# Token transposes ahead of the modulation blocks, modulation in place on two engines, and the last expert pair placed by halves

## Chip, cores and metric

The kernel runs on one core of a Trainium2 chip. The metric is the device time of one execution in microseconds (us), as the median of several runs. Five engines work side by side and meet at semaphores: TensorE (PE, matrix products, results in eight PSUM banks), VectorE (DVE), ScalarE (ACT), GpSimd (POOL) and SyncE (SP, which issues most of the weight loads). Sixteen DMA engines move data between HBM and SBUF.

## What is computed

One step of a two-layer trunk for 128 context tokens and 256 latent tokens of width 1024, all in float32. Layer 0 mixes windowed attention with a gated recurrence, layer 1 is latent attention; each is followed by a mixture of 32 experts, two per token. Every sub-layer begins with a norm whose result is scaled and shifted by vectors that come from a conditioning vector through large weights (`mod_w`, 1024 x 6144 per layer). Cut to what the change touches:

```python
def adaln_input(x, w, shift, scale):
    return rms_norm(x, w) * (1 + scale) + shift
...
for l in range(DEPTH):                                  # DEPTH = 2
    mc = jnp.split(jax.nn.silu(c_ctx) @ mod_w[l] + mod_b[l], 6, axis=-1)
    ms = [m[:, None, :] for m in jnp.split(jax.nn.silu(c) @ mod_w[l] + mod_b[l], 6, axis=-1)]
    hc = adaln_input(ctx, norm1_w[l], mc[0], mc[1])
    hs = adaln_input(lat, norm1_w[l], ms[0], ms[1])
    # mixer of the layer: the first thing it does is  h @ even_w_in  (layer 0)
    ctx = ctx + mc[2] * oc
    lat = lat + ms[2] * os_
    hc = adaln_input(ctx, norm2_w[l], mc[3], mc[4])
    hs = adaln_input(lat, norm2_w[l], ms[3], ms[4])
    ctx = ctx + mc[5] * hier_moe(hc, ...)
    lat = lat + ms[5] * hier_moe(hs, ...)
y_prompt = rms_norm(ctx, final_norm_w)
y_sample = rms_norm(lat, final_norm_w)
```

In `hier_moe` each expert computes `silu(x @ w_gate) * (x @ w_up)`, is weighted by the token's share, and goes through `w_down`.

## The kernel before

The program is written by hand, engine by engine. Each engine has its own function with its own order of instructions; nothing is scheduled by a tool. What has to agree between the engines is the table `matmul_jobs()` (L88): the list of all results that TensorE leaves in PSUM, in TensorE's order. Job number n lands in bank n mod 8, and TensorE may start it when the engine that drains job n - 8 has done so (`emptied`).

**Start.** The 384 tokens are three tiles of 128 (`NT`). ScalarE computes the three norm factors (`norm`, L1444), VectorE multiplies the tokens by them (`normalised`, L1773), and TensorE turns each tile by eight 128 x 128 transposes (`transposed`, L902) so that features lie on partitions; ScalarE and VectorE copy the halves into `hT` (`to_features`, L1452, L1778). Beside that run the modulation vectors of layer 0. They come in blocks of 512 columns, 24 in all (`MODS`); blocks 0 and 1 are the shift and 2 and 3 the scale of the first norm. `modulation(m)` on TensorE (L929) multiplies a block of 2 MB by the two conditioning vectors, VectorE adds the bias (L2153), TensorE turns the row (`turned`, L917) and VectorE copies it into columns of `MODC` (L2127). After block 3 VectorE forms (1 + scale) * norm weight (L2132), and 16 instructions at L2183 scale and shift `hT` in place, eight feature chunks times context and latent. Then `feed` releases TensorE for the first projection block (`win`, L899).

Two constants set the order of this: `MOD_FIRST = 4` blocks go ahead of the projection, and `MOD_EARLY = 3` of them ahead of the token transposes. The loops stand at L1325 and L1332 on TensorE and at L2168 and L2176 on VectorE, with the turn of the norm weights (job `norms`, L1328) between the early blocks and the tokens.

Weights come through three ring slots of 2 MB. SP issues the loads in order (`load`, L616): a load into a slot that was used before waits for the last reader of what lies there, and behind each modulation block SP issues the block's bias (`load_bias`, L625), which for block m waits until VectorE has drained block m - 2 (`modrow_ready`). The order on SP at the start is block 0 (slot 2), block 1 (slot 0), block 2 (slot 1), block 3 (slot 2), projection block (slot 0), next projection block (slot 1), block 4 (slot 2). POOL begins its small loads (tables, router weights, the lower bounds of the forget gates) when the first projection block is there (L757).

**Experts.** Tokens are gathered for two experts at a time, 16 pairs per layer. On TensorE a pair is `gate_up(i)` (L1222), the transposes of the next pair's tokens (`turn`), the transpose of the activation (`turn_act`, L1251) and the down product into banks 5 and 6 (`down`, L1258), two halves of 512 columns. VectorE weighs the two halves and copies them (`copy_y`, L2028); POOL scatters the first 14 pairs to HBM. The last two pairs stay on the chip, pair 14 in `YS` and pair 15 in `YLAST`: `place` (L1278) multiplies them by one-hot matrices `HOT`, so that their rows are added at the right tokens. For each token tile it makes four products of 512 columns, two halves times two pairs, into the two banks that `token_banks` names (L598). Between the last `down` and `place` stands a branch on whether an expert got more tokens than fit (`every_expert`, L1291, on VectorE L2085); it isn't taken here, and every engine jumps over its body.

VectorE then adds, per token tile, the scattered results that came back from HBM (`combine`, L2070, two instructions of 1024 columns at L2074) and the two banks (`add_placed`, L2076, L2081). After layer 1 ScalarE makes the norm of the finished tile and VectorE the last multiply (`final`, L2477, L2480), and SP stores the tile. The order of that end is written out in the last lines of VectorE's function: add tile 0, combine 1, final 0, add 1, combine 2, final 1, add 2, final 2.

## Time and profile before

| | |
|---|---|
| runs of the kernel | 1084.61, 1084.93 and 1089.51 us; median 1084.93 |
| the profiled execution | 1082.99 us; its span, first to last instruction, 1081.2 us |
| busy: PE, DVE, ACT, POOL | 947.9 us (88%), 432.4 (40%), 241.1 (22%), 107.0 (10%) |
| moved by DMA | 320.85 MB, mean 297 GB/s |
| chain that ended last | PE 64%, DMA 16%, DVE 9%, SP's queue 6%, ACT 4%, no visible wait 2% |

The chain follows the work back from the last instruction, at each step to what released it. Its 64% of PE is dense products, its 16% of DMA above all the weights of the experts. A busy share says little of what one stage is worth; for a change in one place the order of time around that place counts, and the wait that ends last there.

### The profile page before, as it was taken

How to read it: one execution, taken by the hardware profiler on the slowest of the kernel's cores; microseconds unless marked ns; L12 is line 12 of the kernel's file. 1: busy time of each engine (PE TensorE's matmuls, PEld its weight loads, DVE VectorE, ACT ScalarE, POOL GpSimd, SP SyncE). 2: the span in 40 equal slices, each digit the busy share in tenths (PEclk: the TensorE clock that was granted, in tenths of full speed). 3: DMA queues.
4: the chain of work that ended last, by engine and by line, in shares of the span. 5: the costliest groups of instructions: out<-in, count | busy, mean ns of one | idle time of the engine just before them, and what ended most of it. 6: DMA issues, size and time to landing. Idle time of an engine off the chain costs nothing.

```text
span 1081.2 us, 15145 instructions
## 1 busy us (share of the span) xinstructions
PE 947.9 (88%) x6262; PEld 500.2 (46%) x6262; DVE 432.4 (40%) x927; ACT 241.1 (22%) x525; POOL 107.0 (10%) x131
## 2 busy tenths in 40 slices
PE   3799999889996999978897989998997999888885
PEld 2566475467455333333343645666465333333332
DVE  0416675676335232221236223556134333212226
ACT  2144344243022100000003123445031011000002
POOL 0500000110000111111101120000002111111100
PEclk8799999999897999998999899999997999998998
DMA  9945373498747999999997182225957999999992
GB/s 355 293 157 195 117 283 129 154 337 315 326 175 274 390 421 425 424 426 425 424 403 292 56 283 78 83 88 223 382 201 286 403 425 424 425 425 426 425 395 105
DMA packets 86986, 320.85 MB, mean 297 GB/s; under 512 B 10348, under 2 KB 13948, under 8 KB 64129
## 3 DMA queue, kind: packets, MB, share of 16 engines
q1 hardware_dynamic: 71440, 288.86, 67.2%
q0 software_dynamic: 13696, 26.14, 7.3%
q10 hardware_dynamic: 1776, 4.81, 1.1%
q8 instruction: 53, 0.87, 0.3%
q14 instruction: 21, 0.16, 0.0%
HBM read 312.95 MB, written 26.53 MB: 314 GB/s over the span
## 4 chain that ended last, share of the span: by engine, by line
PE 64%; DMA 16%; DVE 9%; SPq 6%; ACT 4%; issue 2%; ACTq 0%; DVEq 0%; POOLq 0%
PE bank L899 28%; PE bank L1234 14%; DMA ARENA<-in_moe_w_up 10%; PE bank L1266 6%; SPq L674 4%; DMA ARENA<-in_moe_w_down 3%; PE bank L939 3%; PE bank L1219 2%; DMA ARENA<-in_mod_w 2%; PE bank L1128 1%; PE bank L1100 1%; PE bank L1067 1%; PE bank L907 1%; DVE X L2074 1%; SPq L677 1%
## 5 line engine op out<-in xcount | busy, mean ns | idle before, releaser
L1234 PE MATMUL bank<-ARENA 128*64 128x512 f32 x936 | 223.9, 634 | 33.2 <-DMA ARENA<-in_moe_w_up 31.6
L899 PE MATMUL bank<-ARENA,hT 128*128 128x512 f32 (+3 forms) x480 | 189.8, 556 | 1.8 <-DVE hT L1787 1.8
L1234 PEld LDWEIGHTS bank<-ARENA 128*64 128x64 f32 x936 | 75.6, 146 | 177.9 <-issue 175.5
L899 PEld LDWEIGHTS bank<-ARENA,hT 128*128 128x128 f32 x480 | 92.8, 196 | 91.2 <-issue 78.0
L1266 PE MATMUL bank<-ARENA 128*64 128x512 f32 x512 | 116.9, 598 | 15.1 <-ACT ARENA L1576 15.1
L2020 DVE TENSOR_TENSOR ARENA<-bank,ARENA 128x256 f32<-128x256 f32 x32 | 13.6, 425 | 239.1 <-ACT ARENA L1566 239.1
L1566 ACT ACTIVATE ARENA<-bank 128x256 f32<-128x256 f32 x32 | 12.3, 384 | 368.6 <-PE bank L1234 347.1
L801 POOL DMA_INDIRECT ARENA<-h_dram,ARENA x32 | 35.6, 1111 | 498.6 <-DVE ARENA L2005 285.1
L2035 DVE SCALAR_TENSOR_TENSOR GATE<-bank,ARENA,GATE 128x512 f32<-128x512 f32 x60 | 42.3, 747 | 81.0 <-PE bank L1266 77.5
L939 PE MATMUL bank<-ARENA,cond 128*32 128x128 f32 x1536 | 54.9, 303 | 17.5 <-DMA ARENA<-in_mod_w 17.5
L899 PE MATMUL bank<-hT,ARENA 128*128 128x384 f32 x192 | 65.0, 501 | 5.4 <-DVE hT L2183 5.4
L1266 PEld LDWEIGHTS bank<-ARENA 128*64 128x64 f32 x512 | 33.9, 136 | 76.1 <-issue 54.8
L899 PE MATMUL bank<-ARENA 128*128 128x384 f32 (+3 forms) x192 | 58.0, 531 | 3.1 <-DVE ARENA L2440 2.1
L939 PEld LDWEIGHTS bank<-ARENA,cond 128*32 128x32 f32 x1536 | 47.0, 122 | 23.5 <-issue 16.8
L899 PEld LDWEIGHTS bank<-hT,ARENA 128*128 128x128 f32 x192 | 37.3, 196 | 31.7 <-DVE hT L2183 5.5
L1219 PEld LDWEIGHTS bank<-ident,ARENA 128*128 128x128 f32 x256 | 31.7, 195 | 29.9 <-issue 23.5
L1448 ACT ACTIVATE ARENA<-X 128x1024 f32<-128x1024 f32 x15 | 15.8, 1055 | 123.7 <-DVEq L1897 84.2
L899 PEld LDWEIGHTS bank<-ARENA 128*128 128x128 f32 (+1 forms) x192 | 28.8, 172 | 31.5 <-issue 17.4
L1219 PE MATMUL bank<-ident,ARENA 128*128 128x128 f32 x256 | 38.2, 294 | 4.6 <-DMA ARENA<-h_dram,ARENA 4.6
L806 POOL DMA_INDIRECT y_dram<-GATE,ARENA x28 | 28.0, 1000 | 137.5 <-DVE GATE L2035 132.3
L2024 DVE SCALAR_TENSOR_TENSOR GATE<-GATE,ARENA 128x1024 f32<-128x1024 f32 x32 | 40.9, 1277 | 0.1
L1803 DVE TENSOR_REDUCE smallp<-bank 128x1 f32<-128x384 f32 (+2 forms) x68 | 32.7, 481 | 12.1 <-PE bank L1071 11.5
(303 smaller groups left out, 983.7 us busy)
## 6 DMA issues: line engine op xcount, KB each, us to landing
ARENA<-in_moe_w_down SPq DMA_DIRECT2D x32, 2048.0 KB, 31.0
ARENA<-in_moe_w_gate SPq DMA_DIRECT2D x26, 2048.0 KB, 30.4
ARENA<-in_moe_w_up SPq DMA_DIRECT2D x26, 2048.0 KB, 34.0
ARENA<-in_mod_w SPq DMA_DIRECT2D x24, 2048.0 KB, 10.7
ARENA<-in_even_w_in SPq DMA_DIRECT2D x6, 2048.0 KB, 8.5
ARENA<-in_moe_w_gate SPq DMA_DIRECT2D x8, 1024.0 KB, 11.2
ARENA<-in_moe_w_up SPq DMA_DIRECT2D x8, 1024.0 KB, 14.1
y_dram<-ARENA POOLq DMA_DIRECT2D x2, 3072.0 KB, 15.4
```

The costliest lines, as they stand in the source:

```text
L674: sp.dma_start(gu[:, :, g, lo - first:hi - first], src).then_inc(landed, 16)
L801: pool.indirect_dma_start(XG, None, h2_dram, bass.IndirectOffsetOnAxis(ap=IDX[:, i:i + 1], axis=0), bounds_check=TOK - 1, oob_is_err=False ...
L806: pool.indirect_dma_start(y_dram[layer].rearrange("j t d -> (j t) d"), bass.IndirectOffsetOnAxis(ap=PUT[:, i:i + 1], axis=0), YS, None, bo ...
L899: last = nc.tensor.matmul(out, lhs(c), rhs(c), start=(c == 0), stop=(c == chunks - 1))
L939: last = nc.tensor.matmul(out[32 * j:32 * j + 32, 0:P], cond[:, c, :], w[:, c, j * P:(j + 1) * P], start=(c == 0), stop=(c == DC - 1))
L1219: last = nc.tensor.transpose(banks[c // 4][:, (c % 4) * P:(c % 4 + 1) * P], XG[:, c::DC], ident[:])
L1234: last = nc.tensor.matmul(banks[2 + i % 2][64 * e:64 * e + 64, :], XGT[:, c, 64 * e:64 * e + 64], ahead[:, e, :, c, :] if i == SETS and c ...
L1266: last = nc.tensor.matmul(banks[5 + n][64 * e:64 * e + 64, :], ACTT[:, c, 64 * e:64 * e + 64], w[:, e, c, n * 512:(n + 1) * 512], start=(c ...
L1448: link(nc.scalar.activation(MIX[:, t, :], X[:, t, :], ACT.Square, scale=D ** -0.5, accum_out=small[:, t:t + 1]))
L1803: link(v.tensor_reduce(out=sp_[:, 16 + i:20:len(share)], in_=b[:, 0:len(hs) * nk].rearrange("p (h k) -> p h k", k=nk), axis=AX, op=ALU.max))
L2024: v.scalar_tensor_tensor(out=GS, in0=GATE[:, 1, 1, :], scalar=LATENT[:, i:i + 1], in1=GATE[:, 1, 0, :], op0=ALU.mult, op1=ALU.add).then_in ...
L2035: ins = v.scalar_tensor_tensor(out=y[:, cs], in0=banks[5 + n][:, :], scalar=SHARE[:, i:i + 1], in1=GS[:, cs], op0=ALU.mult, op1=ALU.mult)
```

## The change

At the start only block 0 is left ahead of the token transposes. The norm weights are turned after the tokens. VectorE normalises the tokens after the drain of block 0. The scale columns are formed per block (four chunks after block 2, four after block 3), and the in-place scaling of `hT` is split: VectorE does chunks 0 to 3 before it drains block 3, and chunks 6 and 7 after; ScalarE does chunks 4 and 5.

At the end of each layer's experts, the first half of the last pair's down product has a semaphore of its own (`y_half`), and VectorE copies it while the second half is computed (`copy_last`). One product of `place` in layer 0 and two in layer 1, those of pair 14 whose banks are free, are made before the last down product. `place` then goes half by half. In layer 1 the bank pairs of the token tiles change. In the last lines the two adds of the next tile go ahead of each final multiply. In the branch that isn't taken, early products are closed and made anew.

```diff
-MOD_EARLY = 3
+MOD_EARLY = 1
...
         def token_banks(layer, t):
 
-            first = number[("hT", 1, t, 0)] if layer == 0 else 2 * t
+            if layer:
+                return ((0, 1), (2, 7), (3, 4))[t]
+            first = number[("hT", 1, t, 0)]
             return [(first + n) % BANKS for n in range(2)]
+
+        def placed_early(layer):
+
+            free = [(t, n, b) for t in range(NT) for n, b in enumerate(token_banks(layer, t)) if b in (0, 1, 2, 7)]
+            return free[0:1 + layer]
...
                             if g:
+                                place_first(layer, placed_early(layer)[1:])
                                 pe.wait_ge(pair_up_in[i % SETS], 16 * parts_of(layer, i))
...
+                        if i == PAIRS - 1 and n == 0:
+                            last.then_inc(y_half, 1)
                     last.then_inc(y_filled, 1)
...
                     if i + 1 < PAIRS:
                         turn(i + 1)
+                    else:
+                        place_first(layer, placed_early(layer)[0:1])
                     turn_act(i)
                     down(i)
 
+            def place_first(layer, places, opens=True):
+
+                pe.wait_ge(hot_ready, layer + 1)
+                pe.wait_ge(y_copied, PAIRS * (layer + 1) - 1)
+                for t, n, b in places:
+                    nc.tensor.matmul(banks[b][:, :], HOT[:, 0, t * P:(t + 1) * P], YS[:, n * 512:(n + 1) * 512],
+                                     start=opens, stop=not opens)
+
             def place(layer):
 
-                B = PAIRS * layer
-                pe.wait_ge(hot_ready, layer + 1)
+                early = placed_early(layer)
                 for t in range(NT):
-                    for k in range(LAST):
-                        for n, b in enumerate(token_banks(layer, t)):
-                            pe.wait_ge(y_copied, B + PAIRS if k or b in (5, 6) else B + PAIRS - 1)
-                            y = (YS, YLAST)[k][:, n * 512:(n + 1) * 512]
-                            last = nc.tensor.matmul(banks[b][:, :], HOT[:, k, t * P:(t + 1) * P], y,
-                                                    start=(k == 0), stop=(k == LAST - 1))
+                    for n, b in enumerate(token_banks(layer, t)):
+                        if (t, n, b) not in early:
+                            if b in (5, 6):
+                                pe.wait_ge(last_copied, 2 * layer + b - 4)
+                            place_first(layer, [(t, n, b)])
+                        pe.wait_ge(last_copied, 2 * layer + n + 1)
+                        last = nc.tensor.matmul(banks[b][:, :], HOT[:, 1, t * P:(t + 1) * P], YLAST[:, n * 512:(n + 1) * 512],
+                                                start=False, stop=True)
                     last.then_inc(placed, 1)
...
             for t in range(NT):
                 to_features("hT", 0, t)
+            emptied_now(act, ("hT", 0, 2, 1))
+            act.wait_ge(start_scales, 2)
+            for c in (4, 5):
+                for g, ts in enumerate((slice(0, P), slice(P, TOK))):
+                    ins = nc.scalar.activation(hT[:, c, ts], hT[:, c, ts], ACT.Identity, scale=MODC[:, 0, 1, c, g:g + 1],
+                                               bias=MODC[:, 0, 0, c, g:g + 1])
+            ins.then_inc(start_by_scalar, 1)
...
+                def copy_last():
+
+                    for n, ready in enumerate((y_half, y_filled)):
+                        dve.wait_ge(ready, (B + PAIRS if n else layer + 1))
+                        cs = slice(n * 512, (n + 1) * 512)
+                        v.scalar_tensor_tensor(out=YLAST[:, cs], in0=banks[5 + n][:, :], scalar=SHARE[:, PAIRS - 1:PAIRS], in1=GS[:, cs],
+                                               op0=ALU.mult, op1=ALU.mult).then_inc(last_copied, 1)
+                    dve.wait_ge(last_copied, 2 * layer + 2)
+                    dve.sem_inc(y_copied, 1)
...
-            for c in range(DC):
-                for g, ts in enumerate((slice(0, P), slice(P, TOK))):
-                    ins = v.tensor_scalar(hT[:, c, ts], hT[:, c, ts], MODC[:, 0, 1, c, g:g + 1], MODC[:, 0, 0, c, g:g + 1],
-                                          ALU.mult, ALU.add)
-            feed(ins)
+            modulated_in_place(range(4))
+            drained(3)
+            turned(3)
+            feed(modulated_in_place((6, 7)))
...
             add_placed(1, 0)
             combine(1, 1)
+            add_placed(1, 1)
             dve.wait_ge(final_in, 16)
             final(0)
-            add_placed(1, 1)
             combine(1, 2)
+            add_placed(1, 2)
             final(1)
-            add_placed(1, 2)
             final(2)
```

TensorE's row at the start of the program, before. L939 is a modulation block, L920 the turn of a block's row, L1328 the norm weights, L907 the token transposes:

```order
L939 MATMUL bank<-ARENA,cond 32x128 [waits weight_in2,ident_in,cond_ready]
L939 MATMUL bank<-ARENA,cond 32x128 x31
L920 MATMUL bank<-ident,ARENA 128x128 [waits modrow_ready]
L939 MATMUL bank<-ARENA,cond 32x128 [waits weight_in0]
...
L920 MATMUL bank<-ident,ARENA 128x128 [waits modrow_ready]
L939 MATMUL bank<-ARENA,cond 32x128 [waits weight_in1]
...
L1328 MATMUL bank<-ident,ARENA 128x32 [waits norm_weights_in]
L907 MATMUL bank<-ident,ARENA 128x128 [waits input_for_tensor]
L907 MATMUL bank<-ident,ARENA 128x128 x7
```

The same place now (L950 a block, L931 a block's turn, L1358 the norm weights, L918 the token transposes, L910 the first projection):

```order
L950 MATMUL bank<-ARENA,cond 32x128 [waits weight_in2,ident_in,cond_ready]
L950 MATMUL bank<-ARENA,cond 32x128 x31
L918 MATMUL bank<-ident,ARENA 128x128 [waits input_for_tensor]
L918 MATMUL bank<-ident,ARENA 128x128 x7
...
L1358 MATMUL bank<-ident,ARENA 128x32 [waits norm_weights_in]
L931 MATMUL bank<-ident,ARENA 128x128 [waits emptied_by_vector,modrow_ready]
L950 MATMUL bank<-ARENA,cond 32x128 [waits emptied_by_scalar,weight_in0]
...
L950 MATMUL bank<-ARENA,cond 32x128 [waits emptied_by_scalar,weight_in2]
L950 MATMUL bank<-ARENA,cond 32x128 x31
L931 MATMUL bank<-ident,ARENA 128x128 [waits emptied_by_vector,modrow_ready]
L910 MATMUL bank<-hT,ARENA 128x384 [waits weight_in0,emptied_by_vector,start_by_scalar,input_for_tensor]
```

All 24 token transposes stand between block 0 and block 1, and three blocks follow them instead of one; the projection waits for ScalarE too.

TensorE's row from the last pair of layer 1 to the end, before (L1246 gate and up, L1255 the activation's transpose, L1266 the down product, L1287 the placing; the branch's body is left out):

```order
L1246 MATMUL bank<-ARENA 64x256 [waits act_made,pair_gate_in0,xt_ready_a,xt_ready_v]
...
L1246 MATMUL bank<-ARENA 64x256 [waits pair_up_in0]
...
L1287 MATMUL bank<-GATE,ARENA 128x512 [waits y_copied,hot_ready]
L1287 MATMUL bank<-GATE,ARENA 128x512 [waits y_copied]
L1287 MATMUL bank<-ARENA 128x512 [waits y_copied] x2
L1287 MATMUL bank<-GATE,ARENA 128x512 [waits y_copied] x2
```

The same place now (L1258 gate and up, L1267 the activation's transpose, L1278 the down product, L1299 products of pair 14, L1312 those of pair 15):

```order
L1258 MATMUL bank<-ARENA 64x256 [waits act_made,pair_gate_in0,xt_ready_a,xt_ready_v]
L1258 MATMUL bank<-ARENA 64x256 x15
L1299 MATMUL bank<-GATE,ARENA 128x512 [waits y_copied,hot_ready]
L1258 MATMUL bank<-ARENA 64x256 [waits pair_up_in0]
L1258 MATMUL bank<-ARENA 64x256 x15
L1299 MATMUL bank<-GATE,ARENA 128x512 [waits y_copied,hot_ready]
L1267 MATMUL bank<-ident,ARENA 128x128 [waits actt_ready,act_made]
...
L1312 MATMUL bank<-ARENA 128x512 [waits last_y_half_copied] x2
L1299 MATMUL bank<-GATE,ARENA 128x512 [waits y_copied,hot_ready]
L1312 MATMUL bank<-ARENA 128x512 [waits last_y_half_copied]
```

Both of token tile 0's products of pair 14 went ahead of the down product, one of them between the halves of gate and up; after the branch two products instead of four come before tile 0 is placed. In layer 0 only the second of the two early places is used.

## Rows read from the trace of the kernel before

**Rows 1.** Order of time, 0 to 80 us: start, duration, engine, line [idle before].

```profile
17.79 0.58 SPq L621 DMA_DIRECT2D ARENA<-in_mod_w  x1
...
19.05 2.58 PE L939 MATMUL bank<-ARENA,cond 128*32 128x128 f32 x64 [1.98 <-DMA ARENA<-in_mod_w]
...
19.39 0.20 ACT L1450 ACTIVATE small<-small 128x1 f32<-128x1 f32 x1
...
22.01 1.04 SPq L635 DMA_DIRECT2D ARENA<-in_mod_b  x2
...
23.09 6.30 SPq L621 DMA_DIRECT2D ARENA<-in_even_w_in  x2
...
25.32 3.64 PE L939 MATMUL bank<-ARENA,cond 128*32 128x128 f32 x64 [2.81 <-DMA ARENA<-in_mod_w]
...
29.57 2.07 DVE L1776 TENSOR_SCALAR ARENA<-X,small 128x1024 f32<-128x1024 f32 x3
...
42.99 23.14 PE L899 MATMUL bank<-hT,ARENA 128*128 128x384 f32 x64 [5.36 <-DVE hT L2183]
```

**Rows 2.** Chain of waits, 0 to 48 us: start, duration, what.

```profile
30.37 4.53 PE bank L907 x24
...
35.01 1.93 PE bank L939 x64
...
38.08 4.86 DVE hT L2183 x16
```

**Rows 3.** DMA issues at 17.79 and at 23.09: size, us from issue to landing.

```profile
ARENA<-in_mod_w SPq DMA_DIRECT2D x1, 2048.0 KB, 12.5
...
ARENA<-in_even_w_in SPq DMA_DIRECT2D x1, 2048.0 KB, 12.3
```

**Rows 4.** Stretches: length, PE, PEld, DVE, ACT, POOL busy (records); clock, DMA share, GB/s.

```profile
25.30:29.00 3.70, 3.68 (x65) 3.07 (x65) 0.00 (x0) 0.00 (x0) 0.00 (x0) 0.50 1.05 408
...
43.00:47.50 4.50, 4.50 (x7) 2.51 (x8) 3.19 (x11) 0.52 (x3) 4.50 (x7) 0.50 1.00 264
47.50:66.00 18.50, 18.50 (x58) 10.64 (x56) 0.00 (x0) 1.48 (x3) 1.82 (x3) 1.00 0.28 36
```

**Rows 5.** ScalarE: four scale-and-shift (order of time), and a 512-column copy (groups).

```profile
323.22 1.49 ACT L1463 ACTIVATE hT<-bank,MODC 128x128 f32<-128x128 f32 x4
...
L1454 ACT ACTIVATE hT<-bank 128x512 f32<-128x512 f32 x3 | 1.8, 598 | 13.7 <-PE bank L907 13.7
```

**Rows 6.** Chain of waits, end of layer 0's experts.

```profile
574.80 0.93 issue
575.73 3.69 PE bank L1287 x8
...
579.43 1.30 DVE X L2081 x2
```

**Rows 7.** Order of time, VectorE in the same stretch.

```profile
574.92 1.41 DVE L2035 SCALAR_TENSOR_TENSOR ARENA<-bank,ARENA,GATE 128x512 f32<-128x512 f32 x2 [3.61 <-PE bank L1266]
...
576.47 2.48 DVE L2074 TENSOR_TENSOR X<-X,ARENA 128x1024 f32<-128x1024 f32 x2
```

**Rows 8.** Order of time, end of layer 1's experts.

```profile
1048.53 3.67 PE L1246 MATMUL bank<-ARENA 128*64 128x256 f32 x32 [0.88 <-DMA ARENA<-in_moe_w_up]
...
1053.15 0.50 PE L1255 MATMUL bank<-ident,ARENA 128*128 128x128 f32 x2 [0.94 <-DVE ARENA L2020]
...
1057.90 1.41 DVE L2035 SCALAR_TENSOR_TENSOR ARENA<-bank,ARENA,GATE 128x512 f32<-128x512 f32 x2 [3.61 <-PE bank L1266]
...
1059.77 1.96 PE L1287 MATMUL bank<-GATE,ARENA 128*128 128x512 f32 x4 [1.99 <-DVE ARENA L2035]
...
1063.48 1.28 DVE L2081 TENSOR_TENSOR X<-X,bank 128x512 f32<-128x512 f32 x2 [1.55 <-PE bank L1287]
```

**Rows 9.** Order of time and waits, VectorE's last multiplies.

```profile
1072.58 1.28 DVE L2480 SCALAR_TENSOR_TENSOR ARENA<-X,small,ARENA 128x1024 f32<-128x1024 f32 x1
...
DVE ARENA L2480 <- ACT small L1450: 1.8, 1, 1.8
```

More of the change, by code:

```diff
@@ L170, in matmul_jobs @@
         modulation(n)
-    add(("norms",), "v")
     for t in range(NT):
         to_features("hT", 0, t)
+    add(("norms",), "v")
     for n in range(MOD_EARLY, MOD_FIRST):
@@ L1294, in every_expert @@
                     pe.wait_ge(pairs_over, layer + 1)
+                    place_first(layer, placed_early(layer), False)
                     pe.wait_ge(F["h_in"], 16)
@@ L1321, in every_expert @@
                     pe.wait_ge(F["y_emptied"], 6 * EXPERTS + 4)
+                    place_first(layer, placed_early(layer))
             pe.wait_ge(cond_ready, 1)
@@ L1326, in _ @@
                 modulation(m)
-            pe.wait_ge(normw_in, 32)
-            nc.tensor.transpose(bank(("norms",))[:, 0:32], nwrow[0:32, :], ident[0:32, 0:32]).then_inc(bank_filled, 1)
             for t in range(NT):
@@ L1331, in _ @@
                 transposed("hT", 0, t)
+            pe.wait_ge(normw_in, 32)
+            nc.tensor.transpose(bank(("norms",))[:, 0:32], nwrow[0:32, :], ident[0:32, 0:32]).then_inc(bank_filled, 1)
             for m in range(MOD_EARLY, MOD_FIRST):
@@ L2128, in turned @@
                                             bk[:, 0:P].rearrange("p (j r) -> p j r", r=32)[:, :, 0:2]))
-                if b in (3, 9):
+                if m in (2, 3):
+                    emptied_now(dve, ("modT", m))
+                    cs = slice(4 * (m - 2), 4 * (m - 1))
+                    nw = NW[:, 0, cs].unsqueeze(2).to_broadcast([P, DC // 2, 2])
+                    link(v.scalar_tensor_tensor(out=MODC[:, 0, 1, cs, :], in0=MODC[:, 0, 1, cs, :], scalar=1.0, in1=nw,
+                                                op0=ALU.add, op1=ALU.mult))
+                    dve.sem_inc(start_scales, 1)
+                    if m == 3:
+                        dve.sem_inc(modc_ready, 1)
+                elif b in (3, 9):
                     emptied_now(dve, ("modT", m))
@@ L2145, in modulation, with drained @@
                     turned(turned_before(m))
+                drained(m)
+            def drained(m):
                 bk = filled(dve, ("mod", m))
@@ L2175, in _, with modulated_in_place @@
                 to_features("hT", 0, t)
-            for m in range(MOD_EARLY, MOD_FIRST):
-                modulation(m)
-            turned(MOD_FIRST - 1)
+            b = filled(dve, ("norms",))
+            emptied_by_me(v.tensor_copy(NW[:].rearrange("p n c -> p (n c)"), b[:, 0:32]))
+            def modulated_in_place(chunks):
+                for c in chunks:
+                    for g, ts in enumerate((slice(0, P), slice(P, TOK))):
+                        ins = v.tensor_scalar(hT[:, c, ts], hT[:, c, ts], MODC[:, 0, 1, c, g:g + 1], MODC[:, 0, 0, c, g:g + 1],
+                                              ALU.mult, ALU.add)
+                return ins
+            modulation(1)
+            modulation(2)
+            turned(2)
             emptied_now(dve, ("hT", 0, 2, 0))
             emptied_now(dve, ("hT", 0, 2, 1))
-            for c in range(DC):
-                for g, ts in enumerate((slice(0, P), slice(P, TOK))):
-                    ins = v.tensor_scalar(hT[:, c, ts], hT[:, c, ts], MODC[:, 0, 1, c, g:g + 1], MODC[:, 0, 0, c, g:g + 1],
-                                          ALU.mult, ALU.add)
-            feed(ins)
+            modulated_in_place(range(4))
+            drained(3)
+            turned(3)
+            feed(modulated_in_place((6, 7)))
             v.memset(ZERO[0], 0.0).then_inc(zero_made, 1)
```

16 lines of the change are left out of this document (10 added, 6 removed).

## Prediction

> **What bounds the kernel now.** I read the chain of waits first (which work ended last, step by step), then the order of time at its two weak places, then the landings and the granted clock. Over the whole span the chain runs through TensorE and the weight stream, and most of it is not touched. The change works on four short stretches in which TensorE stands still.
>
> The first is the start. Four modulation blocks of 2 MB come in one after the other, then the first projection block. TensorE works on each as it lands: block 1 at 19.05, block 2 at 25.32 [rows 1]. Only after block 2 does VectorE normalise the three token tiles (29.57, 2.07 us), although ScalarE had the last tile's scale at 19.39 + 0.20 = 19.6 [rows 1]. Then come 24 transposes (4.53 us), block 3, and 16 in-place multiplies on VectorE (4.86 us) [rows 2]; the first projection begins at 42.99 [rows 1]. So what ends last there is not the DMA. Block 3 was issued at 17.79 [rows 1] and took 12.5 us, so it lay there from 30.3; the projection's weights were issued at 23.09 and took 12.3, so they lay there from 35.4 [rows 3]. Between 35.4 and 42.99 TensorE waits for our own order of work: 7.6 us.
>
> The second and third are the ends of the two expert stages, the fourth is the final norm; they come below with their terms.
>
> **Start.** The token turns move into the holes in which TensorE waits for blocks 1 and 2. Step by step, as an estimate from the rows: the last tile is normalised at 19.6 + 0.69 (a third of 2.07) = 20.3, its eight transposes end at 20.3 + 1.5 (a third of 4.53) = 21.8, two single turns (the norm weights and block 0) follow within about 1 us, since the whole way from the end of block 3 (35.01 + 1.93) to the first in-place multiply (38.08) took 1.14 and holds one of them [rows 2]. Block 1 therefore starts at 22.8 instead of 19.05. Blocks of the same form have taken 1.93, 2.58 and 3.69 [rows 1, 2], so it ends between 24.7 and 26.5, and block 2 starts between 25.3 (its landing) and 27.6 (26.5 + 1.14).
>
> Block 3 can't start before 30.3, and with the short durations TensorE is there in time; with 3.69 for both blocks before it, it starts at 27.6 + 3.69 + 1.14 = 32.4. Meanwhile VectorE does eight of the sixteen multiplies (half of 4.86 = 2.43) and is done before block 3 ends: they cost nothing, and if TensorE finished block 3 early they would be late by at most that. After block 3 comes the 1.14 of drain, turn and scale, then four multiplies on VectorE (1.2) beside four on ScalarE. That form on ScalarE is not in the trace: four of 128 columns took 1.49, one of 512 columns 0.6 [rows 5], and two of the four are 256 wide, so 1.5 to 1.9; I take 1.7, and it is the later of the two engines. Behind these four ScalarE has only work that waits for loads issued after the projection's weights.
>
> Which duration for block 3? It comes after a wait of some 2 us, and the nearest row is block 1, which took 2.58 after a wait of 1.98 (block 2: 3.64 after 2.81) [rows 1]. So 30.3 + 2.6 + 1.14 + 1.7 = 35.8: a gain of 7.2. Best: 1.93, which meets the weights at 35.4 (7.5). Worst: all three blocks at 3.69, so 32.4 + 3.69 + 1.14 + 1.9 = 39.1 (3.9).
>
> The granted clock in block 2 was 0.50, the 1.2 GHz level, while TensorE was fed in pieces, and the first projection began at 0.50 too and held it for 4.5 us [rows 4], which is worth 2.25. TensorE now waits some 3 us ahead of it instead of 5.36 [rows 1], so this may fall away; I count nothing and keep 2.25 for the good end. The Trainium skill (TensorE: Matmul & The Clock Gate, HAM oscillation — how this bites in real kernels) speaks against the new order: short bursts between DMA waits start cold each time. By it block 3 takes 3.69 and the projection starts at 36.9, so that the gain is 6.1 and the median 1075.2; the trace agrees for block 2 and only in part for block 1.
>
> Each moved drain releases a load. SP issues block 3's bias (22.01, 1.04 us) only after block 1 is drained, and behind it the projection's weights [rows 1]: from 23.09 this goes to 26 or 28. The queue holds block 3 until 30.3, and 25.3, 30.3 and 35.4 stand 5 us apart, so the transfers run back to back; a load issued before 28 keeps its place, at no cost.
>
> **End of layer 0.** Before, VectorE copies both halves after the whole down product (574.92, 1.41), adds the returned results (2.48) [rows 7], and TensorE needs a jump (0.93 idle) and four products for token tile 0 (3.69), which ends last: add at 579.43 [rows 6]. Now the first half is copied under the second half's product, so VectorE's copies end 0.7 earlier and it is through with the results at 574.92 + 0.71 + 0.2 + 2.48 = 578.3. TensorE has three products left, 0.92 each: 575.73 + 2.77 = 578.5. The add begins between 578.5 and 578.3 + 0.48 (the most that VectorE's own jump can have taken between 576.47 + 2.48 and 579.43): gain 0.6 to 0.9, taken 0.75. The early product stands where TensorE waits for the activation, 0.94 in layer 1's row [rows 8], and is 0.92 long: cost 0 to 0.1.
>
> **End of layer 1.** Two products go early. One stands ahead of the second half of the last gate and up product, where TensorE waits 0.88 for weights [rows 8]; the other under the same 0.94. After the jump (1.99 idle here) two are left: 1059.77 + 1.85 = 1061.6, and the add, at 1063.48 before, could follow. VectorE: 1057.90 + 0.71 + 0.2 + 2.48 = 1061.3, plus its jump. With 0.48 as in layer 0 that is 1061.8: gain 1.7. It stood idle 1.55 [rows 8], so the jump may take up to that: 1062.9, gain 0.6. The same engine's jump in layer 0 is the nearest row; less 0.1 for the early products: 1.6. The Trainium skill (Runtime: NRT & Kernel Launch, Instruction fetch mechanics) says that a taken branch beyond the fetched window waits for a fetch, which by TensorE's 1.99 in layer 1 would speak for the 0.6 and a median of 1075.1; no row here shows VectorE's fetch.
>
> **Final norm.** Before, VectorE waits 1.8 for ScalarE's norm of the last tile, and the middle tile's final multiply (1.28) lies before that [rows 9]. Now it lies inside the wait: gain 1.28, at least 0.9 if the last two stores crowd each other.
>
> **Sum.** 7.2 + 0.75 + 1.6 + 1.28 = 10.8. The profiled execution took 1082.99 (span 1081.2), so 1072.2 by it; the median of the runs is 1084.93, so 1074.1. Ends: 7.5 + 2.25 + 0.9 + 1.7 + 1.28 = 13.6 gives 1071.3; 3.9 + 0.5 + 0.5 + 0.9 = 5.8 gives 1079.1. Nothing between start and expert stages waits for a load issued at a fixed time, and the expert weights start when the mixer ends, so a gain at the start should shift all that follows.
>
> **Rivals.**
> *The projection's weights become the bound.* If they land 12.3 us after their issue whatever lies in the queue, they are there at 38.3 to 40.3, the start gains 2.7 to 4.7 (3.7), the total is 7.3: 1077.6. For: the issue goes back by 3 to 5 us. Against: the even 5 us between landings.
> *The start's gain is hidden.* The forget-gate chain on VectorE and ScalarE, fed by small loads that POOL issues when the projection's weights land, sets the pace of the first layer instead of TensorE; then 3.6 is left: 1081.3. Against: those loads have more than 10 us until they are needed, and TensorE's chain goes from product to product behind 42.99.
> *Slower: half clock.* TensorE, worked in pieces up to the projection, is held at 0.50 through its first block. Every microsecond of that block's work at full clock then costs one more; from 10.8 us on the change loses, and the 18.5 us that the block ran after 47.5 make 1074.1 + 18.5 = 1092.6. For: 0.50 in block 2. Against: after 4.5 us of dense work the clock rose [rows 4].
>
> **How the numbers follow.** Forecast 0.73, late weights 0.14, hidden start 0.10, half clock 0.03. About 0.5% (5.4 us) is what a measurement of this kernel can tell from no change: the first two are faster, 0.87; the third is within, 0.10; slower 0.03. The range holds the forecast with its ends and most of the late weights: 1071 to 1080.
>
> **What would show it.** Right: the first projection at 35.4 to 37; TensorE's 24 transposes before block 1; block 3 still starting near 30.3; first add after the placing 0.6 to 0.9 (layer 0) and 0.6 to 1.7 (layer 1) earlier against the down product; VectorE's wait for the last norm under 0.6. Wrong: the first projection waiting for its weights past 36.5; the block after it at clock 0.50 for more than 5 us; the distance from the first projection to the first expert product grown; a wait for copies ahead of the last activation's transpose.

## The result, and the profile after

The changed kernel took 1079.15 us (median of 12 runs, 1072.16 to 1082.37) and the kernel before, in runs beside it, 1085.33: ratio 0.9927, 95% interval 0.9907 to 0.9946. The median lies inside the predicted range, near its slow end. The change is 7.9 us by the ratio and 6.2 by the medians, some 3 us short of the forecast of 10.8. The profiled execution took 1074.06 us, with a span of 1072.2: 9.0 us under the profiled one of before.

**Start.** TensorE in order of time (start, duration, engine, line, operation [idle before <- releaser]), and ScalarE's four multiplies:

```profile
17.71 1.09 PE L918 MATMUL bank<-ident,ARENA 128*128 128x128 f32 x8 [1.82 <-DVE ARENA L1811]
...
22.37 1.95 PE L950 MATMUL bank<-ARENA,cond 128*32 128x128 f32 x64
...
24.99 1.96 PE L950 MATMUL bank<-ARENA,cond 128*32 128x128 f32 x64
...
29.66 3.26 PE L950 MATMUL bank<-ARENA,cond 128*32 128x128 f32 x64 [1.97 <-DMA ARENA<-in_mod_w]
...
34.28 1.86 ACT L1652 ACTIVATE hT<-hT,MODC 128x128 f32<-128x128 f32 x4 [12.08 <-DVEq L2181]
...
36.24 22.57 PE L910 MATMUL bank<-hT,ARENA 128*128 128x384 f32 x64 [2.52 <-ACT hT L1652]
```

Against [rows 1] the turns stand ahead of block 1, blocks 1 and 2 no longer wait for weights, and the projection starts at 36.24 instead of 42.99: 6.75 us. By the end of that projection's block it is 7.3, since the block took 22.57 instead of 23.14.

**End of layer 0** (the last down product before, the same now, and VectorE behind it, answering to [rows 6, 7]):

```profile
571.15 3.65 PE L1266 MATMUL bank<-ARENA 128*64 128x512 f32 x16 [0.47 <-ACT ARENA L1576]
```

```profile
563.78 3.65 PE L1278 MATMUL bank<-ARENA 128*64 128x512 f32 x16 [0.47 <-ACT ARENA L1604]
...
568.49 2.49 DVE L2120 TENSOR_TENSOR X<-X,ARENA 128x1024 f32<-128x1024 f32 x2 [0.26 <-DVEq L2071]
571.34 1.29 DVE L2127 TENSOR_TENSOR X<-X,bank 128x512 f32<-128x512 f32 x2 [0.36 <-PE bank L1312]
```

The add follows 7.56 us behind the start of the last down product; before it was 8.28 (571.15 to 579.43).

**End of layer 1**, TensorE and then VectorE (before: [rows 8]):

```profile
1023.89 8.52 PE L1245 MATMUL bank<-ARENA 128*64 128x512 f32 x32 [4.24 <-DMA ARENA<-in_moe_w_up]
...
1037.80 3.62 PE L1258 MATMUL bank<-ARENA 128*64 128x256 f32 x32
1041.35 1.13 PE L1299 MATMUL bank<-GATE,ARENA 128*128 128x512 f32 x2
1042.41 3.67 PE L1258 MATMUL bank<-ARENA 128*64 128x256 f32 x32
1046.01 1.12 PE L1299 MATMUL bank<-GATE,ARENA 128*128 128x512 f32 x2
1047.03 0.51 PE L1267 MATMUL bank<-ident,ARENA 128*128 128x128 f32 x2
1048.00 3.65 PE L1278 MATMUL bank<-ARENA 128*64 128x512 f32 x16 [0.47 <-ACT ARENA L1604]
1051.84 1.98 PE L1312 MATMUL bank<-ARENA 128*128 128x512 f32 x4 [0.18 <-issue]
...
1052.71 2.49 DVE L2120 TENSOR_TENSOR X<-X,ARENA 128x1024 f32<-128x1024 f32 x2 [0.26 <-DVEq L2071]
1055.55 1.28 DVE L2127 TENSOR_TENSOR X<-X,bank 128x512 f32<-128x512 f32 x2 [0.35 <-DVE X L2120]
...
1067.84 1.28 DVE L2546 SCALAR_TENSOR_TENSOR ARENA<-X,small,ARENA 128x1024 f32<-128x1024 f32 x1 [0.40 <-ACT small L1478]
```

The second early product (1046.01) lies under the activation, as foreseen: TensorE's next step starts 4.62 us behind the second half, before and after. The first one (1041.35) stands in a place where TensorE no longer waits: the gate and up product of pair 14, the last pair but one, ran 8.52 us here, and in the kernel before 7.09. That product and the last multiply, before:

```profile
1031.54 7.09 PE L1234 MATMUL bank<-ARENA 128*64 128x512 f32 x32 [1.33 <-DMA ARENA<-in_moe_w_up]
...
1076.90 1.28 DVE L2480 SCALAR_TENSOR_TENSOR ARENA<-X,small,ARENA 128x1024 f32<-128x1024 f32 x1 [1.84 <-ACT small L1450]
```

The add now waits for VectorE's own work and not for TensorE. The last multiply waits 0.40 for the norm instead of 1.84, and starts 12.29 behind the first add instead of 13.42.

Two things did not fit. Layer 1's expert weights were issued 7.7 us earlier (750.12, before 757.83), but the second half of the last gate and up product came only 6.1 earlier. And the runs are 6.2 us apart by their medians and 7.9 by the ratio, where the two profiled executions are 9 apart.

### The profile page after: what moved, and what is told of

It reads as the page before. It is cut to its first block, busy times and chain, and to the rows that moved or that the text cites. A ratio compares the mean times of both kernels' runs of the same rounds, so it can differ in the third digit from the quotient of the medians.

```text
span 1072.2 us, 15167 instructions
## 1 busy us (share of the span) xinstructions
PE 944.5 (88%) x6262; PEld 497.3 (46%) x6262; DVE 432.1 (40%) x924; ACT 242.1 (23%) x529; POOL 106.6 (10%) x131
## 4 chain that ended last, share of the span: by engine, by line
PE 63%; DMA 17%; DVE 9%; SPq 5%; ACT 4%; issue 2%; DVEq 0%; ACTq 0%; POOLq 0%
PE bank L910 28%; DMA ARENA<-in_moe_w_up 13%; PE bank L1245 13%; PE bank L1278 6%; SPq L685 3%; PE bank L950 3%; DMA ARENA<-in_mod_w 2%; PE bank L1230 2%; DMA ARENA<-h_dram,ARENA 2%; PE bank L1139 1%; DVE X L2120 1%; PE bank L1258 1%; PE bank L1111 1%; PE bank L1078 1%; SPq L688 1%
## 5 line engine op out<-in xcount | busy, mean ns | idle before, releaser
L910 PE MATMUL bank<-ARENA,hT 128*128 128x512 f32 (+3 forms) x480 | 188.8, 553 | 1.8 <-DVE hT L1822 1.8
L910 PEld LDWEIGHTS bank<-ARENA,hT 128*128 128x128 f32 x480 | 92.1, 194 | 90.8 <-issue 78.1
L1278 PE MATMUL bank<-ARENA 128*64 128x512 f32 x512 | 116.9, 598 | 15.1 <-ACT ARENA L1604 15.1
L1278 PEld LDWEIGHTS bank<-ARENA 128*64 128x64 f32 x512 | 33.9, 136 | 76.0 <-issue 54.8
L910 PE MATMUL bank<-hT,ARENA 128*128 128x384 f32 x192 | 64.4, 498 | 2.5 <-ACT hT L1652 2.5
L950 PE MATMUL bank<-ARENA,cond 128*32 128x128 f32 x1536 | 53.4, 298 | 14.2 <-DMA ARENA<-in_mod_w 14.2
L910 PE MATMUL bank<-ARENA 128*128 128x384 f32 (+3 forms) x192 | 58.0, 531 | 3.1 <-DVE ARENA L2506 2.1
L950 PEld LDWEIGHTS bank<-ARENA,cond 128*32 128x32 f32 x1536 | 45.8, 120 | 19.8 <-issue 16.0
L910 PEld LDWEIGHTS bank<-hT,ARENA 128*128 128x128 f32 x192 | 37.0, 194 | 28.7 <-DVE hT L2239 2.7
L910 PEld LDWEIGHTS bank<-ARENA 128*128 128x128 f32 (+1 forms) x192 | 28.8, 172 | 31.5 <-issue 17.4
```

The costliest lines, as they stand in the source:

```text
L910: last = nc.tensor.matmul(out, lhs(c), rhs(c), start=(c == 0), stop=(c == chunks - 1))
L950: last = nc.tensor.matmul(out[32 * j:32 * j + 32, 0:P], cond[:, c, :], w[:, c, j * P:(j + 1) * P], start=(c == 0), stop=(c == DC - 1))
L1278: last = nc.tensor.matmul(banks[5 + n][64 * e:64 * e + 64, :], ACTT[:, c, 64 * e:64 * e + 64], w[:, e, c, n * 512:(n + 1) * 512], start=(c ...
```

## Experiments

Theory: the four terms are there as worked out, the start passes through whole, and what is missing was lost at the end of layer 1, where the early product has nothing to hide under. Rivals: the weight stream takes back part of the start's gain; the terms were read from an execution of before that is not typical. The chain from start to end is cut at five points, so that executions can be compared piece by piece; the first column is a start in the trace, each of the others a difference of two starts.

| kernel | first projection starts | from it to layer 0's first add | to layer 1's first weight issue | to layer 1's first add | to the last multiply |
|---|---|---|---|---|---|
| before | 42.99 | 536.44 | 178.40 | 305.65 | 13.42 |
| e3_final_only | 41.62 | 537.18 | 181.33 | 306.43 | 12.29 |
| e10_before_pair_fill | 43.10 | 537.75 | 180.67 | 304.08 | 13.41 |
| e6_split_only | 38.09 | 537.57 | 181.64 | 306.45 | 13.41 |
| e1_start_only | 35.77 | 534.83 | 178.39 | 305.88 | 13.41 |
| e2_halves_only | 39.35 | 536.22 | 178.40 | 307.03 | 13.41 |
| e5_turns_only | 39.12 | 537.40 | 181.25 | 304.23 | 12.29 |
| changed kernel | 36.24 | 535.10 | 178.78 | 305.43 | 12.29 |
| again | 36.02 | 536.34 | 181.32 | 306.65 | 12.29 |
| again_2 | 35.88 | 536.67 | 180.96 | 306.82 | 12.29 |
| e4_one_early | 36.55 | 537.06 | 178.49 | 306.07 | 12.30 |
| e7_start_fill | 36.40 | 531.43 | 181.19 | 306.38 | 12.29 |
| e8_pair_fill | 36.93 | 537.68 | 178.47 | 303.99 | 12.29 |
| e9_both_fills | 37.09 | 532.53 | 178.55 | 303.72 | 12.28 |

**e1_start_only**: the hunks of the diff that concern the start, on the kernel before.

> The kernel before with the start of the change alone: token turns ahead of block 1, chunks modulated in place by two engines; the ends of the expert stages and the final norm stay as before. Theory (the start passes through whole): first projection at 36.2 as in the changed kernel, the first product after the mixer of layer 0 some 7.3 us earlier than before, the last down product of layer 1 6 to 7.7 us earlier, and the median 6 to 7.5 us under before, near 1078.5. Rival (the start's gain is taken back by the weight stream of layer 1's experts or by the forget-gate chain): the milestones lose the 7.3 on the way and the median is under 3 us below before.

Median 1080.74 against 1086.04: ratio 0.9951 (0.9928 to 0.9974), 5.3 us less. In its trace the projection waits for its weights, not for ScalarE as in the changed kernel:

```profile
29.97 1.96 PE L941 MATMUL bank<-ARENA,cond 128*32 128x128 f32 x64 [1.69 <-DMA ARENA<-in_mod_w]
...
35.77 22.43 PE L901 MATMUL bank<-hT,ARENA 128*128 128x384 f32 x64 [3.10 <-DMA ARENA<-in_even_w_in]
```

The 7.2 us of the start are still 8.6 at the first add of layer 1 (1063.48 to 1054.87): nothing takes them back. So the start is not hidden. By the runs it is worth 5.3, but their interval (2.8 to 7.8 us) does not tell that from 7.2.

**e2_halves_only**: the placing by halves and the early products, on the kernel before.

> The kernel before with the placing by halves and the early products alone, in both layers; start and final norm as before. Theory: from the last down product to the first add 7.56 instead of 8.28 us in layer 0 and 7.55 instead of 9.36 in layer 1, of which the early product between the halves of the last gate and up product gives back 0.2 to 1.1 (before, TensorE waited 0.88 there for weights, and the product is 1.06 long). Net 1.4 to 2.3 us under before. Rival (the early products delay the stage by as much as they save): within 0.5 us of before, with the last down product of layer 1 2 us later against its weight stream.

Median 1083.73 against 1086.04: 0.9979 (0.9958 to 1.0), too small to tell apart from either. Its trace told two other things. First, its start is that of before, line for line, and the projection began at 39.35, not 42.99:

```profile
19.37 3.15 PE L948 MATMUL bank<-ARENA,cond 128*32 128x128 f32 x64 [2.46 <-DMA ARENA<-in_mod_w]
...
25.08 1.96 PE L948 MATMUL bank<-ARENA,cond 128*32 128x128 f32 x64 [1.69 <-DMA ARENA<-in_mod_w]
...
31.32 1.95 PE L948 MATMUL bank<-ARENA,cond 128*32 128x128 f32 x64
...
39.35 23.12 PE L908 MATMUL bank<-hT,ARENA 128*128 128x384 f32 x64 [5.33 <-DVE hT L2219]
```

Block 2 ran in 1.96 where [rows 1] have 3.64, at a granted clock of 1.00 (25 to 27 us) where [rows 4] have 0.50, and the 24 transposes behind it in 2.84 where [rows 2] have 4.53. The granted clock is the share of full speed that TensorE got: 1.00 is its 2.4 GHz level, 0.50 the 1.2 GHz level. Second, pair 14 ran slow (9.96), and the second half of the last product came 293.9 us behind the first weight issue, where before it was 290.7.

**e4_one_early**: the changed kernel with one early product in layer 1.

```diff
-            return free[0:1 + layer]
+            return free[0:1]
```

> The changed kernel with one early product in layer 1 instead of two: the one between the halves of the last gate and up product goes back behind the jump. Theory (the weights of the second half lay there already, so the early product cost its whole length): from the start of the first half to that of the second 3.5 to 3.7 instead of 4.44 us, the add still 7.55 us behind the last down product since VectorE's combine ends last there, and 0.8 to 1.0 us under the changed kernel. Rival (a wait for weights takes the product's place, as before): 4.4 us again, wait of 0.8, no difference.

```profile
1026.41 9.82 PE L1245 MATMUL bank<-ARENA 128*64 128x512 f32 x32 [4.36 <-DMA ARENA<-in_moe_w_up]
...
1041.62 7.08 PE L1258 MATMUL bank<-ARENA 128*64 128x256 f32 x64
1048.63 1.12 PE L1299 MATMUL bank<-GATE,ARENA 128*128 128x512 f32 x2
```

The two halves follow each other without a gap (7.08), so no wait takes the product's place, and the add still comes 7.55 us behind the down product. From the last pair's first half to the add it is 16.55 us instead of 17.75 (1037.80 to 1055.55): the early product between the halves cost its whole length (1.06) and a little more. The medians (1077.37, and 1078.34 for the changed kernel beside it) can't resolve that.

**again** and **again_2**: the changed kernel, unaltered.

> The changed kernel once more, for the runs beside it and for a second trace. Theory (the runs between 1072 and 1082 us differ in one stretch, the weight stream of layer 1's experts, whose waits fall differently): the start at 36.2 and the mixer's end near 750 again, and the difference from the first trace behind 820. Rival: the difference lies at the start (half clock, or the weights' landing later than 35.5).

> The changed kernel once more beside the version with extra products. Expected: first projection at 35.5 to 36.9 whatever the clock does, the second half of the last gate and up product 290.9 (pair 14 fast) or 292 to 294 us (pair 14 slow) behind the first weight issue, the first add 13.1 us behind that in either case.

Medians 1078.34 and 1078.20; ratios to before 0.9934 (0.9902 to 0.9965) and 0.9924 (0.9897 to 0.9952). The start is steady at 35.88 to 36.24. The expectation on where executions differ was half right: layer 1's weight stream gives 1.2 to 1.4 us, but 1.2 to 1.6 come ahead of layer 0's first add and 2.2 to 2.5 between that add and the weight issue. Of these last, layer 1's mixer gives 1.3 at one place; the same attention products, first in the changed kernel, then in again:

```profile
699.46 1.53 PE L1111 MATMUL bank<-ARENA 128*64 128x128 f32 x24 [0.53 <-ACT ARENA L1583]
```

```profile
700.59 2.83 PE L1111 MATMUL bank<-ARENA 128*64 128x128 f32 x24 [0.53 <-ACT ARENA L1583]
```

**e5_turns_only** and **e6_split_only**: the two parts of the start, each alone.

```diff
-            modulated_in_place(range(4))
             drained(3)
             turned(3)
-            feed(modulated_in_place((6, 7)))
+            feed(modulated_in_place(range(8)))
```

> The changed kernel with the token turns still moved but all sixteen in-place multiplies on VectorE behind block 3. Theory: the first projection waits for 4.9 us of multiplies after the last scale (33 to 34), so it starts at 38.2 to 39.2, 2 to 3 us after the changed kernel's, with its weights landed long before. Rival (the split does nothing since the weights are the bound): 36.5 or less.

> The kernel before with the multiplies split (first four chunks behind block 2's turn, four on VectorE and four on ScalarE behind block 3), the token turns still behind block 2; the expert ends and the final norm as before. Theory (the turns' place is the larger part): block 3 is drained only after the eight multiplies that wait for the turns, so the first projection starts at 38 to 42, 1 to 3 us ahead of before. Rival (the split alone brings the whole gain): 36.5 or less.

They start the projection at 39.12 and 38.09, neither at 36. In e6 block 2 ran in 1.95 as in e2, whose start is before's; against that one the split is worth 1.3 alone (39.35 to 38.09). With the turns moved it is worth 39.12 less 36.24, 2.9, because the eight early multiplies then lie in the wait for block 3. These two ran for their traces alone (one run each, 1080.46 and 1083.29).

**e8_pair_fill**: does the clock make pair 14 slow?

```diff
+                    if layer == 1 and 8 <= i < PAIRS - 1:
+                        busy(banks[2 + i % 2], 10)
                     w = pair_gu(i % SETS).rearrange("p e g (c n) -> p e g c n", c=DC)
```

> The changed kernel with ten extra 128-column products of the identity (0.23 us each at full clock, their result is overwritten) ahead of the wait for weights in pairs 8 to 14 of layer 1. Theory (the waits of 4 us drop TensorE's clock, so that every other pair runs its 7.09 us gate and up product in 8.5 to 10 us; whether pair 14 is a slow or a fast one is decided by how early TensorE reaches pair 8, and the changed kernel has had it slow): all of pairs 9 to 14 at 7.1 us, and the second half of the last gate and up product 290.8 us after the first weight issue, where the weights end, instead of 292.3 and 293.5; the early product then costs 0.1. The median 1.5 to 2.5 us under the changed kernel. Rival (the extra products only fill and the end of the stage is set by the early product's own length, 1.06): 291.8 or later, gain under 1.

```profile
994.80 7.09 PE L1252 MATMUL bank<-ARENA 128*64 128x512 f32 x32 [0.91 <-DMA ARENA<-in_moe_w_up]
...
1010.78 7.09 PE L1252 MATMUL bank<-ARENA 128*64 128x512 f32 x32 [0.89 <-DMA ARENA<-in_moe_w_up]
...
1026.83 7.09 PE L1252 MATMUL bank<-ARENA 128*64 128x512 f32 x32 [0.97 <-DMA ARENA<-in_moe_w_up]
1039.32 3.62 PE L1265 MATMUL bank<-ARENA 128*64 128x256 f32 x32
1042.87 1.12 PE L1306 MATMUL bank<-GATE,ARENA 128*128 128x512 f32 x2
1043.93 3.67 PE L1265 MATMUL bank<-ARENA 128*64 128x256 f32 x32
```

All pairs from 8 to 14 took 7.09, and the second half came 290.85 us behind the first issue (753.08), as the theory had it. The granted clock tells the same story; first this kernel from pair 8 to the last product, then the changed kernel (length, PE, PEld, DVE, ACT, POOL busy; clock, DMA share, GB/s):

```profile
930.50:1043.90 113.40, 104.33 (x562) 50.87 (x560) 27.19 (x41) 8.80 (x21) 14.12 (x14) 1.00 1.01 423
```

```profile
927.30:1042.40 115.10, 97.24 (x440) 38.89 (x440) 27.20 (x41) 8.79 (x21) 13.12 (x13) 0.93 1.01 422
```

The cause is thus shown in the trace: 1.4 to 3.0 us between the weight issue and the add (303.99 against 305.43 to 307.03 with two early products and a slow pair 14; e5, whose pair 14 was fast without extra products, has 304.23). The median, 1078.33 at 0.9936 (0.9910 to 0.9962), doesn't show it.

**e10_before_pair_fill**: the same edit on the kernel before.

> The kernel before with ten extra 128-column products of the identity ahead of the wait for weights in pairs 8 to 14 of layer 1 (their result is overwritten). Theory: pairs 9 to 14 all at 7.1 us, the second half of the last gate and up product 290.8 us behind the first weight issue, and the median 0 to 2 us under before, since before has either pair 14 fast (290.7) or slow (292.8). If TensorE's jump to the placing costs little here (idle under 0.5 instead of 1.99), the first add comes 13.6 us behind that, otherwise 14.95. Its start is that of before: 39.3 or 43.

1085.83 against 1086.47: 1.0006 (0.9980 to 1.0032), no difference. In the trace the pairs ran at 7.09, the second half came at 290.3, and the jump to the placing left no idle time.

**e3_final_only**: the order of the last adds and multiplies, on the kernel before.

> The kernel before with the new order of the last adds and final multiplies alone. Theory: from the first add to the last final multiply 12.3 instead of 13.4 us, 1.1 us under before, less than the runs can tell. Its start is that of before and should be one of two: first projection near 39.3 where block 2 runs at full clock (1.96), near 43 where it runs at half clock (3.64). Rival: only one of these starts exists on a chip, and the 39.35 seen beside the 42.99 came from elsewhere.

1086.85 against 1086.47: 1.0005 (0.9980 to 1.0030). The trace has the 1.1 us (12.29), and pair 14 slow. The start was neither of the two expected: block 2 took 2.68 and the projection began at 41.62. So it is a range, not two values.

**e7_start_fill** and **e9_both_fills**: extra products at the start (six ahead of block 3, eight ahead of the projection); then these with e8's and one early product.

```diff
+                out = bank(key)
+                if m == 3:
+                    busy(out, 6)
                 weights_arrived(pe, key)
...
                 if layer == 0:
+                    b = WIN_ORDER[0]
+                    busy(bank(("qff", b - 2, 0)), 8)
                     new_input()
```

> The changed kernel with six extra 128-column products of the identity ahead of the wait for modulation block 3 and eight ahead of the first projection's wait (their results are overwritten). Theory (the first projection runs its first 4 us at half clock only because TensorE stands 2.5 us idle ahead of it): the projection starts when its weights land, 35.5 to 36.5, and its first block takes 20.8 to 21.5 us instead of 22.4 to 23.7; 1.2 to 2.5 us under the changed kernel. Rival (the clock at the start falls whatever TensorE does): block at 22.4 or more, and up to 1 us later at the start, since the extra products run at half clock and end after the weights' landing.

> The changed kernel with the extra products at the start (six and eight) and in pairs 8 to 14 of layer 1 (ten each), and one early product in layer 1 instead of two. Theory (the two clock losses are independent of each other): first projection block 20.9 us long, pairs 9 to 14 of layer 1 all 7.1 us, second half of the last gate and up product 290.8 us behind the first weight issue, add 7.55 us behind the last down product; the span 1068 to 1071 and the median 3 to 5 us under the changed kernel beside it. Rival (what is gained ahead is waited for behind): the median within 1.5 us of the changed kernel's.

```profile
36.40 20.88 PE L910 MATMUL bank<-hT,ARENA 128*128 128x384 f32 x64 [0.83 <-ACT hT L1661]
```

```profile
37.09 20.88 PE L910 MATMUL bank<-hT,ARENA 128*128 128x384 f32 x64 [1.28 <-DMA ARENA<-in_even_w_in]
```

The block takes 20.88 in both instead of 22.43 to 23.79. e7's median is 1076.76 (0.9924, 0.9896 to 0.9952): no more than the changed kernel's 0.9934 and 0.9924. Part of the difference lies outside the span: e7's runs last 2.4 to 3.1 us longer than their spans, those of the changed kernel and of e9 1.7 to 1.9; why is open. e9 took 1071.81 (1068.69 to 1080.17, 7 runs), 0.9891 (0.9848 to 0.9933), against again_2's 1078.20 in runs beside it; by the means 1073.7 and 1078.0, 4.3 us apart, give or take 4.0. It is the fastest of all, with a span of 1068.5 in its profiled execution. It differs from the changed kernel by three things at once (both sets of extra products and one early product fewer), so the runs don't tell what each is worth.

## Why the prediction was right, and where it failed

The range and the sign held; the forecast was 3 us too good, and two of its terms, the start and the end of layer 1, were the reason.

**Start: right in kind, too large.** The projection starts at 36.24 = 29.66 (block 3 lands) + 3.26 + 1.36 to ScalarE's first multiply + 1.86 + 0.10. I had put 35.8. Block 3 took longer than its nearest row, and in the six executions with this start it took 1.95 to 3.26 while the start moved only from 35.77 to 36.93: in four of them the weights end last. The rival of late weights was thus right as to which wait ends last, but not in its size: 0.4 to 1.5 us behind the 35.4, not 3 to 5; in two of the four (36.55 and 36.93) the sign that I had named for it, weights past 36.5, was there. What failed is the other end of the difference. 42.99 was one draw: four executions with the old start give 42.99, 39.35, 41.62 and 43.10, mean 41.8, the new start 36.2 in the mean. The term is 5.5 in the mean, which agrees with e1's 5.3. The row that said so was in the prediction: block 2 at clock 0.50 [rows 4]. I took it as part of the old order's length and asked only what the new order would make of the clock. (The 3.69 that the prediction takes as a block's longest time is block 2 in the chain of waits; in order of time [rows 1] it is 3.64, which moves the worst end by some 0.15.)

The rule on the clock that I weighed (the Trainium skill, TensorE: Matmul & The Clock Gate, HAM oscillation — how this bites in real kernels) was nearer to the truth for the kernel before than for the one after: the old start is the one that short pieces between waits slow down. In the new one, blocks 1 and 2 follow the transposes without a wait for weights and took 1.95 or 1.96 in every trace. Block 3 still follows such a wait: it took 1.95 or 1.96 in four of the six traces and 2.48 and 3.26 in the two where the wait was longest (2.24 and 1.97), so the trace agrees with the rule there in part.

**End of layer 0: right.** 0.75 foreseen, 0.72 from the down product to the add; from the last pair's first half to the add, early product included, 16.63 instead of 17.28: 0.65.

**End of layer 1: right for the execution I read, nothing in the mean of these executions.** 1.6 foreseen. From the last pair's first half to the add:

| | pair 14 in 7.09 us | pair 14 in 8.5 to 10 us |
|---|---|---|
| old order | 19.46 (before), 19.47 (e1), 17.79 (e10) | 17.16 (e3), 17.16 (e6) |
| two early products | 17.75 (e5, e8) | 17.74 to 17.76 (changed kernel, again, again_2, e2, e7) |
| one early product | 17.26 (e9) | 16.55 (e4) |

Against before and e1 the change gains 1.7, against e10, where the jump cost nothing, 0; in the right column it loses 0.6. Where pair 14 is slow, TensorE reaches the last product after its weights have landed: the wait of 0.88, which was to hide the early product, is gone, and the jump, 1.99 in [rows 8], costs 0.18 to 0.46 in the old order. The rule on fetches behind a jump (the Trainium skill, Runtime: NRT & Kernel Launch, Instruction fetch mechanics) was weighed for VectorE and would have left a gain of 0.6; VectorE's idle times there are 0.26 and 0.35 in each trace with the change, so VectorE doesn't show it. The failed step is the cover: I named the wait that hides the product, but did not ask whether the wait, and TensorE's jump of 1.99, are there in each execution. Without extra products the way from weight issue to add is 306.1 in the mean of four executions with the old end and 306.1 in the mean of six with the change: in these executions the whole term is gone. That pair 14 was slow in two of four with the old end and in five of six with the change may be chance; whether the change favours it isn't settled. Were it slow in half of them either way, the term would be some 0.8 (an estimate from the same ten).

**Final norm: right.** 1.28 foreseen, 1.12 to 1.13 in each pair of executions.

**Sum.** 5.5 + 0.7 + 0 + 1.1 = 7.3. The three comparisons of the changed kernel with before gave 7.9, 7.2 and 8.3 by their ratios, each give or take 2 to 3.5. The half clock in the projection's first block, the third rival, came, but not for long. Over the block's first 5 us the granted clock was 0.66 to 0.71 in three of the six executions with the new start (changed kernel, again_2, e1) and 0.50 in the other three (again, e4, e8), which is the sign that I had named; from 43 us on it was 1.00 in all six. The block took 22.43 to 23.79 there, 23.1 in the mean, and 23.2 in the mean of the four with the old start. So it cost no more than before, and the 2.25 of the good end did not come either. That the result lies inside the range owes something to the range's width: its slow end allowed for a start worth only 3.9, but for slow blocks in the new order, and what the start lost was on the side of the old one.

## What to carry to other kernels

A gap in one profiled execution is not a constant: before its length is booked as a gain, look for a granted clock below 1.00 or a wait for a transfer right ahead of it, and take the start or the gap from several executions. A step put into a wait is free only as long as that wait ends last, and an engine that arrives later, for whatever reason, turns it into cost; when there are two such places, use the one whose wait comes from the chain itself (here the activation) and not from a transfer. Where TensorE had to wait for weights anyway, work thrown away in that wait kept its clock up and shortened the stretch in the trace; in the runs only both places together, with one early product fewer, came out faster than the changed kernel, and just clear of the noise (4.3 us, give or take 4.0).

## What the runs showed of the hardware

Layer 1's weight-bound pairs swing between two forms: after a wait near 4 us the gate and up product takes 8.5 to 10 us, TensorE is then late and waits 1.6 us or less for the next weights, and that product takes 7.09, so that the next wait is near 4 again. Two neighbouring pairs of before, and the granted clock of each (length, PE, PEld, DVE, ACT, POOL busy; clock, DMA share, GB/s):

```profile
951.72 8.78 PE L1234 MATMUL bank<-ARENA 128*64 128x512 f32 x32 [3.38 <-DMA ARENA<-in_moe_w_up]
967.24 7.09 PE L1234 MATMUL bank<-ARENA 128*64 128x512 f32 x32 [1.16 <-DMA ARENA<-in_moe_w_up]
```

```profile
951.70:960.50 8.80, 8.78 (x33) 3.20 (x33) 0.00 (x0) 0.00 (x0) 0.00 (x0) 0.81 1.01 425
967.20:974.40 7.20, 7.16 (x33) 2.78 (x34) 0.33 (x1) 0.04 (x1) 1.00 (x1) 1.00 1.01 420
```

From pair 8 on, slow and fast pairs take turns in each kernel without extra products there, so pair 8 sets which they are. Its own wait does not decide it alone: 2.62 us was followed by 7.09 (before) and 2.18 by 8.72 (e2), but a wait of 2.52 by 7.09 in e5 and by 8.62 in e6. The weights land at the same time either way (up weights of pair 14 at 273.7 to 273.9 us behind the first issue in before, changed kernel and e2), so the swing costs nothing until the last pair.

TensorE's jump from the pairs to the placing in layer 1 took 1.99, 2.00 and 1.84 us in three executions (before, e1, e5) and 0 to 0.47 in the rest. It is not TensorE's code alone, since e3, with 0.18, leaves that as in before. Of the eleven executions without extra products in the pairs, these three are the ones whose pair 14 took 7.09; but with extra products (e8, e9, e10) pair 14 took 7.09 and the jump 0 to 0.32. What decides it stays open. With the change the add no longer depends on it: 13.14 us behind the second half with 1.84 as with 0.18.

From layer 0's first add to layer 1's first weight issue it is 178.4 to 178.8 in seven executions and 180.7 to 181.6 in the other seven, old and new kernels in both groups: one stretch of the changed kernel's attention (690 to 703 us) ran at clock 1.00 where again's (690 to 705) ran at 0.89. The 24 attention products shown under again took 1.53 us in all seven of the first group and 2.17 to 2.83 in all seven of the second, each time behind the same wait of 0.53 for ScalarE. The 1.9 to 3.3 us between the groups are more than each of the three smaller terms, and a part of why single runs of one kernel lie up to 10 us apart.
